# Expert stage of an encoder block on one Trainium2 core: two landing buffers for the raw u, each load asked for half a pair ahead

**Trace summary.** The page is one execution under the profiler, slowest core; times in us unless marked ns, Lnnn a source line. Parts: engine busy times, 40 slices in busy tenths (PEclk is TensorE's granted clock), DMA queues, the critical chain, the costliest instruction groups (busy, mean ns, idle before and its releaser), DMA issues. The chain is left out here.

```text
span 5382.7 us, 69055 instructions
## 1 busy us (share of the span) xinstructions
PE 4569.1 (85%) x23172; PEld 3724.8 (69%) x23172; DVE 3662.7 (68%) x7429; ACT 1526.6 (28%) x2729; POOL 2223.2 (41%) x1840
## 2 busy tenths in 40 slices
PE   7999996655699889867288699999999899999998
PEld 6888885444344477555167588888888788888887
DVE  2000001786577523589988689899899898999998
ACT  3111100555477521111077222222222222222121
POOL 3222211454244211144466454454455554554553
PEclk9999998677799999988689799999999999999999
DMA  4222211100411143100047888888888888888887
GB/s 131 88 79 88 79 58 53 47 19 10 168 59 52 65 169 110 51 28 28 8 148 226 332 305 305 303 313 307 302 312 307 304 305 305 310 301 306 306 305 278
DMA packets 376377, 978.51 MB, mean 182 GB/s; under 512 B 31096, under 2 KB 155800, under 8 KB 375960
## 3 DMA queue, kind: packets, MB, share of 16 engines
q0 software_dynamic: 156416, 575.12, 29.3%
q1 hardware_dynamic: 218688, 397.83, 22.2%
q10 hardware_dynamic: 1152, 4.19, 0.2%
HBM read 858.96 MB, written 116.75 MB: 181 GB/s over the span
## 5 line engine op out<-in xcount | busy, mean ns | idle before, releaser
L2364 PE MATMUL e_ph<-e_x,e_u 128*128 128x384 f32 x6144 | 1220.7, 340 | 61.9 <-DVE e_x L2429 52.5
L2364 PEld LDWEIGHTS e_ph<-e_x,e_u 128*128 128x128 f32 x6144 | 1106.9, 191 | 153.7 <-POOL e_u L2337 41.7
L2386 PE MATMUL e_po<-e_v,e_w 128*128 128x512 f32 x3840 | 1019.0, 401 | 156.6 <-DVE e_w L2450 144.6
L2386 PEld LDWEIGHTS e_po<-e_v,e_w 128*128 128x128 f32 x3840 | 714.1, 190 | 305.6 <-issue 176.2
L2344 POOL DMA_INDIRECT e_row<-in_v_exp,expert_tok x512 | 607.0, 1185 | 581.6 <-DVE e_tok L2489 527.5
L2344 POOL DMA_INDIRECT e_row<-in_u_rows,expert_tok x512 | 595.5, 1163 | 569.8 <-DVE e_row L2478 522.9
L324 PE MATMUL proj_acc<-xn,w_tile 128*128 128x512 f32 (+1 forms) x3456 | 677.6, 358 | 4.3 <-POOL w_tile L354 4.3
L2489 DVE SCALAR_TENSOR_TENSOR e_tok<-e_row,e_slot,e_tok 128x1024 f32<-128x1024 f32 x512 | 649.7, 1274 | 6.1 <-DMA e_tok<-h_tok_dram 6.1
L324 PEld LDWEIGHTS proj_acc<-xn,w_tile 128*128 128x128 f32 x3456 | 575.0, 188 | 106.8 <-POOL w_tile L354 4.5
L2478 DVE SCALAR_TENSOR_TENSOR e_row<-e_row,e_tok 128x1024 f32<-128x1024 f32 x512 | 619.0, 1213 | 6.2 <-DMA e_row<-in_u_rows,expert_tok 6.0
L284 DVE COPY proj_out<-proj_acc 128x1280 f32<-128x1280 f32 x25 | 37.3, 1492 | 659.2 <-PE proj_acc L324 646.1
(11 more groups left out here) (314 smaller groups left out, 6729.9 us busy)
## 6 DMA issues: line engine op xcount, KB each, us to landing
e_u_raw<-in_u_exp SPq DMA_DIRECT2D x128, 512.0 KB, 6.6
e_v_raw<-in_v_exp SPq DMA_DIRECT2D x128, 512.0 KB, 5.0
gates_dram<-g_out SPq DMA_DIRECT2D x6, 8192.0 KB, 30.3
e_g<-gates_dram SPq DMA_DIRECT2D x128, 384.0 KB, 6.7
feat_dram<-proj_out POOLq DMA_DIRECT2D x50, 640.0 KB, 5.9
w_raw<-in_w_feat SPq DMA_DIRECT2D x50, 512.0 KB, 4.9
raw<-feat_dram SPq DMA_DIRECT2D x22, 640.0 KB, 6.2
mx_gate<-feat_dram SPq DMA_DIRECT2D x16, 640.0 KB, 4.0
```

The costliest lines, as they stand in the source:

```text
L2364: ins = nc.tensor.matmul(ph[q % 2][:, 0:tn], u[b][j][:, kk, :], xs[m][:, kk, t0:t0 + tn], start=(i == 0), stop=(i == 3 * DC - 1))
L2386: ins = nc.tensor.matmul(out, w[b][j][:, blk * P:(blk + 1) * P], v[2 * odd + b][m][:, half * HALF:(half + 1) * HALF], start=(n == 0 and (f ...
```

**Timings so far.**

- median of three runs: 5388.15 us (5385.07 to 5392.02)
- the profiled execution, its own time: 5384.37 us
- its span, first to last instruction: 5382.7 us
- DVE busy over the span: 3662.7 us (68%)
- PE busy over the span: 4569.1 us (85%)
- ACT, POOL busy: 1526.6 us, 2223.2 us
- `experts`: first load asked for at: 2973.1 us of the span

**Reference program.**

```
xn   = RMSNorm(x);  proj = xn @ W_in
h    = x + W_out( sigmoid(g_ssd) * SSD(xn) + sigmoid(g_attn) * DiffAttention(xn) )
y    = h + PEER(RMSNorm(h))
PEER: per token and head, 16 of 128*128 one-neuron experts are picked by product keys;
      out = sum over the picked experts of gate * gelu(x . u[expert]) * v[expert]
```

**Change tried.**

`e_u_raw` becomes two buffers with a semaphore each, one for even and one for odd groups, and SP's list is put in a new order: the load of group 2p+3 goes out as soon as `rest_u` has read the odd group 2p+1, before the loads of v; the load of group 2p+4 goes out when `rest_u` has read the even group 2p+2, where before the load of 2p+3 stood. At the stage's start the load of group 1 no longer waits for group 0. ACT's and DVE's lists keep their order. To make room (512 KB), the three constant tables are freed ahead of the stage, for which `expert_tok` and `gate_tok` are allocated first; in `project` the buffer `x_sq` (a result that nobody reads) is laid into the output buffer `out[0]`, which ACT writes later in its own list.

```diff
-        x_sq = sb("x_sq", [P, D])
+        x_sq = out[0][:, 0:D]
...
-        u_raw, v_raw = sb("e_u_raw", [P, DC * P]), sb("e_v_raw", [P, D])
+        u_raw, v_raw = [sb(f"e_u_raw{b}", [P, DC * P]) for b in range(2)], sb("e_v_raw", [P, D])
...
-                load_u(0)
+                load_u(0, 0)
...
-                sp.wait_ge(u_lo, 1)
-                load_u(1)
+                load_u(1, 1)
                 load_v(0)
...
-                def ahead(p, first=False):
-
+                sp.wait_ge(u_lo, 1)
+                load_u(2, 0)
+
+                def ahead(p, first=False, more=True):
+
+                    sp.wait_ge(u_lo, 2 * p + 2)
+                    load_u(2 * p + 3, 1)
                     if not first:
                         sp.wait_ge(v_lo, 2 * p + 1)
                         load_v(2 * p + 1)
-                    sp.wait_ge(u_lo, 2 * p + 2)
-                    load_u(2 * p + 2)
                     sp.wait_ge(v_lo, 2 * p + 2)
                     load_v(2 * p + 2)
                     sp.wait_ge(wt_done, NQ * p + 3)
                     load_g(2 * p + 2, 0)
-                    sp.wait_ge(u_lo, 2 * p + 3)
-                    load_u(2 * p + 3)
+                    if more:
+                        sp.wait_ge(u_lo, 2 * p + 3)
+                        load_u(2 * p + 4, 0)
                     sp.wait_ge(wt_done, NQ * p + 4)
                     load_g(2 * p + 3, 1)
...
-                def split_u(k, b):
-                    act.wait_ge(u_in, 16 * (k + 1))
-                    nc.scalar.activation(whole(u[b][0]), u_raw[:], ACT.Copy).then_inc(u_hi, 1)
+                def split_u(b, n):
+                    act.wait_ge(u_in[b], 16 * n)
+                    nc.scalar.activation(whole(u[b][0]), u_raw[b][:], ACT.Copy).then_inc(u_hi, 1)
...
                         if s == 1 and more:
-                            split_u(2 * p + 2 + b, b)
+                            split_u(b, p + 2)
```

More of the change, by code:

```diff
@@ L192, in square @@
                         act.wait_ge(rc_done, n - 1)
-                    nc.scalar.activation(x_sq[:], x_in[b][:], ACT.Square, accum_out=ms[:, b:b + 1]).then_inc(sq_done, 1)
+                    nc.scalar.activation(x_sq, x_in[b][:], ACT.Square, accum_out=ms[:, b:b + 1]).then_inc(sq_done, 1)
                 square(0)
@@ L2200, in experts @@
         h_in = [sem(f"e_h_in{s}") for s in range(2)]
-        u_in, v_in = sem("e_u_in"), sem("e_v_in")
+        u_in, v_in = [sem(f"e_u_in{b}") for b in range(2)], sem("e_v_in")
         g_in = [sem(f"e_g_in{b}") for b in range(2)]
@@ L2217, in _, with load_u @@
             def _(sp):
-                def load_u(k):
-                    sp.dma_start(u_raw[:], u_exp[bass.ds(k, 1)].rearrange("a p n -> (a p) n")).then_inc(u_in, 16)
+                def load_u(k, b):
+                    sp.dma_start(u_raw[b][:], u_exp[bass.ds(k, 1)].rearrange("a p n -> (a p) n")).then_inc(u_in[b], 16)
                 def load_v(k):
@@ L2263, in _ @@
                 sp.dma_start(tok[:], h_tok[0:GT, :].rearrange("(c p) n -> p c n", p=P)).then_inc(tok_in, 16)
-                with sp.Fori(TURN, PAIRS - 1) as p:
+                with sp.Fori(TURN, PAIRS - 2) as p:
                     ahead(p)
+                ahead(PAIRS - 2, more=False)
                 sp.wait_ge(v_lo, 2 * PAIRS - 1)
@@ L2311, in _ @@
                     act.dma_start(landing[k], xn2_feat[k * P:(k + 1) * P, GT:]).then_inc(x_in[k], 16)
-                split_u(0, 0)
+                split_u(0, 1)
                 for k in range(DC):
@@ L2336, in rest_u @@
                     pool.wait_ge(u_hi, k + 1)
-                    nc.gpsimd.tensor_tensor(whole(u[b][1]), u_raw[:], whole(u[b][0]).bitcast(F32), ALU.subtract).then_inc(u_lo, 1)
+                    nc.gpsimd.tensor_tensor(whole(u[b][1]), u_raw[b][:], whole(u[b][0]).bitcast(F32), ALU.subtract).then_inc(u_lo, 1)
                 def fetch(r):
@@ L2455, in rest_u @@
                     dve.wait_ge(u_hi, k + 1)
-                    nc.vector.tensor_tensor(whole(u[b][1]), u_raw[:], whole(u[b][0]).bitcast(F32), ALU.subtract).then_inc(u_lo, 1)
+                    nc.vector.tensor_tensor(whole(u[b][1]), u_raw[b][:], whole(u[b][0]).bitcast(F32), ALU.subtract).then_inc(u_lo, 1)
                 def rest_v(p, odd, b):
@@ L2608, in encoder_block @@
     with ExitStack() as ctx:
[L2609 to L2616, removed]
         expert_tok = ctx.enter_context(nc.sbuf_tensor("expert_tok", [P, GB, KEYS], U32))
         gate_tok = ctx.enter_context(nc.sbuf_tensor("gate_tok", [P, GB, KEYS], F32))
-        with nc.sbuf_tensor("xn2", [P, DC, T], F32) as xn2, nc.sbuf_tensor("wo", [P, DC, D], F32) as wo:
-            mix(nc, c, feat, yn_feat, o_feat, a["w_ssd"], a["w_attn"], a["w_out"], wo, xn2)
+        with ExitStack() as front:
+            c = constants(nc, front)
+            project(nc, c, a["x"], a["gain1"], a["w_feat"], a["w_v"], a["w_dt"], feat, v_tok, dt_tok)
             c.end_stage()
-            route(nc, c, a["x"], wo, a["gain2"], xn2, a["w_q"], a["keys"], h_tok, hn_tok, routed, xn2_feat, expert_tok, gate_tok)
+            ssd(nc, c, feat, dt_tok, a["conv_w"], a["conv_b"], a["vec32"], a["d_col"], a["ssd_gain"], yn_feat)
             c.end_stage()
-        spread_gates(nc, c, routed, gates)
-        c.end_stage()
+            attention(nc, c, feat, v_tok, a["rel_bias"], a["bucket_hot"], a["q_gain"], a["k_gain"], a["lam_vecs"],
+                      a["sub_gain"], o_feat)
+            c.end_stage()
+            with nc.sbuf_tensor("xn2", [P, DC, T], F32) as xn2, nc.sbuf_tensor("wo", [P, DC, D], F32) as wo:
+                mix(nc, c, feat, yn_feat, o_feat, a["w_ssd"], a["w_attn"], a["w_out"], wo, xn2)
+                c.end_stage()
+                route(nc, c, a["x"], wo, a["gain2"], xn2, a["w_q"], a["keys"], h_tok, hn_tok, routed, xn2_feat, expert_tok, gate_tok)
+                c.end_stage()
+            spread_gates(nc, c, routed, gates)
+            c.end_stage()
         experts(nc, c, xn2_feat, h_tok, hn_tok, gates, a["gain2_row"], expert_tok, gate_tok, a["u_exp"], a["v_exp"], a["u_rows"], y)
```

**After the run.** The kernel now needs 3.6% less time.

The change takes **5195.03 us** (median of 4 runs, 5190.72 to 5202.18) against 5388.56 (median of 4). The ratio is 0.9641, 95% interval 0.9629 to 0.9653: 3.6% faster, where 5194 us had been forecast. The profiled execution has a span of 5195.0 us against 5382.7 before.

A forecast was written before the change was run, and what follows sets the result against it. A loop through DVE, the odd u's load, ACT's copy and w was taken to set the period. 5384.4 - 212.0 + 19 - 1 = 5190.4 us, plus 3.8 for the median, gave 5194 us; range 5165 to 5285.

The forecast's parts named there:

- Nothing of the stall is left at this place, and 212.0 us go.: Expert stage: DVE's wait for the rounded w from ACT, behind the late odd u, disappears, 212.0 us less.
- The odd v: Expert stage: v lands after 5.6 us instead of 4.6, so DVE waits 0.3 us in each of 62 periods, +19 us.
- the pause: During the old stall no rows are requested, so v met nearly empty queues and took 4.6 us; the change ends this.
- DVE's own work: Expert stage: DVE needs 33.50 us per period with its small gaps, the 36.85 us period less the 3.35 us wait.
- the near tie: Expert stage: the floors of DVE (33.50 us) and PE (33.36 us) per period are 0.14 us apart.
- PE's floor: Expert stage: PE's matmuls need 33.36 us per period, twelve units of 2.78 us.
- PE becomes the bound: Rival, expert stage: with slow restarts PE needs 34.1 us per period, 5213 us in all; chance 0.16.
- PE's clock: Expert stage: some clock comes back as PE idles less, but DVE gains nothing: 0, at worst a few us.
- The start of the stage: The load of group 1 goes out about 4.5 us sooner into full DMA engines: 0 to -4.5 us, taken as -1.
- The DMA is crowded: Rival, expert stage: v takes 6.8 us, DVE waits 1.5 us per period, 93 us instead of 19, 5268 us; chance 0.22.
- The range: Whole kernel: the time should lie between 5165 and 5285 us 8 times in 10.
- the first rival: Expert stage: crowded DMA makes v late, 5268 us, up to 5285 with 2.0 us of wait; chance 0.22.

The follow-up runs named there:

- u_late: The change with both landing buffers kept, but each u asked for at the old moment: 5388.98 us, ratio 0.9996 to the kernel before.
- room_only: The kernel before with only the change's allocation (constants freed, `x_sq` in `out[0]`, one u buffer): 5390.39 us, ratio 0.9998 to the kernel before.
- w_ahead: The kernel before, one u buffer, with ACT's copy of u put behind its w copy: 5296.89 us, ratio 0.9826 to the kernel before.
- v_first: The change, but SP asks for the v of group 2p+1 ahead of the u of group 2p+3: 5181.75 us, ratio 0.9613 to the kernel before.
- dve_light: The change with DVE's dot products and blends over half of each row: 5166.04 us, ratio 0.9583 to the kernel before.
- vv_first: The change, but the u of group 2p+3 is asked for after both loads of v: 5173.79 us, ratio 0.9598 to the kernel before.
- pe_light: The change with 8 of PE's 168 matmuls of a period left out: 5187.81 us, ratio 0.9626 to the kernel before.
- after_again: The change itself once more, for comparison on the same chip: 5190.33 us, ratio 0.9629 to the kernel before.

**Why the prediction was right, step by step.**

- **"Nothing of the stall is left at this place, and 212.0 us go."** 210.8 did. `u_late` and `room_only` show that it was the earlier request and not the buffer or the addresses, and `w_ahead` that the path was the one described.
- **The odd v, +19 us (0.3 us in each of 62 periods).** It is 13.1 us (14.2 less 1.1), in 25 waits rather than in every period, since v lands now in time and now later (6.4 us at 3423.38). The reason that carried the weight was wrong, though. "It was so short for a reason that the change takes away", namely the pause: `v_first` has no pause either and waits only 2.8 us. What counted was the 3 us head start of the u in the same queue, named there second, and thought small by the 1.3 us that its bytes need. That the size came out near is luck in good part: 5.6 us had been chosen between 4.6 and 8.0 for both reasons together, it happened to be the measured median, and neither reason had been priced by itself.
- **DVE's own work, 33.50 us.** A little too high. Periods without any wait are 33.31 to 33.33 us in the first half of the stage and 33.40 to 33.42 in the second; the period of 36.85 us from which the 3.35 was taken was one between others of 36.3 to 37.3. Since the sum took the wait off the whole time and didn't build it from periods, this didn't enter it. But it moved the near tie: in the first half of the stage DVE's floor is at PE's 33.36 or a little under it, in the second 0.05 us above.
- **PE's floor, 33.36 us.** Confirmed by `dve_light` to a few hundredths: `vv_first`, on the other chip, runs at 33.32 us through most of the first half with PE busy for all of it (1010.00 of 1010 us). "PE becomes the bound" is not what happened in the change, as `pe_light` shows, but it is where the next gains end: in the first half of `vv_first` PE has no idle time and the period is the same 33.32 us as the change has where DVE waits for nothing.
- **PE's clock, 0.** As said: the granted clock went from 0.99 to 1.00 in the windows, and DVE's waits add up to the difference of the spans within 0.3 us without a term for it.
- **The start of the stage, -1 us.** 0. ACT takes up the second u 19.7 us after the first load was asked for before and 19.8 us after it now, though it is asked for at 3.9 instead of 8.2 us. The DMA engines were full from 2977 us on (share 1.02 to 1.03 in the kernel before, 1.02 to 1.04 from 2980.7 after), and the v of group 0, which stands behind that u in SP's list, moved forward with it.
- **"The DMA is crowded" (0.22, 5268 us)** didn't occur: at 336 GB/s over the stage there was room. As to the figure of about 358 GB/s for a core's share of HBM (the Trainium skill, DMA: Bandwidth & Descriptors, first table): 6 us from 3418 to 3424 moved 398 GB/s after the change, and the four stretches of 4 us from 2977 to 2993 moved 408 to 413 before it, so the higher rate holds for 16 us at least. Over the halves of the stage no run here moved more than 341, so none tests it there.
- **The range.** That the first rival "with its neighbours up to 2.0 us of wait reaches 5285" is added up wrongly: 62 x 2.0 = 124 us on 5194 - 19 = 5175 is 5299. The measured time lies far from that end.
- **What lay outside the sum:** two late rows (3.6 us), 3.1 us more at the load of tokens, and the later start of the stage (3.6 us). `after_again` has no such late rows, and its median is 4.7 us lower.
- **How near it is, and by what luck.** From one profiled execution to the other the forecast was -194.0 us, and -187.7 was measured. The 10.3 us outside the sum were offset by 5.9 us that the wait for v did not take. The median of the change then lay 1.6 us under its profiled execution, where the forecast had put it 3.8 above. That 5194 and 5195.03 agree within about 1 us says less than the two main terms do.

The window from 3418 to 3424:

```profile
3418.00:3424.00 6.00, 6.00 (x32) 5.43 (x32) 6.00 (x10) 1.00 (x2) 1.95 (x2) 1.00 1.02 398
```

**What to carry to other kernels.**

When a late transfer stalls an engine, look who stands behind it in the list of the engine that takes it up: here an exchange of two instructions on ScalarE gave 95 us where the second buffer with well placed requests gave 217. In this kernel the second buffer was worth only the earlier request that it permits (`u_late`: nothing), and the earliest request was not the best one: going out ahead of v on the same queue, it made v late (13.4 us of waits against 2.8). Price a removed wait by what the next bound leaves of it, and measure the engines' floors by periods that have no wait in them.

**What had not been expected of the hardware.**

A load of 512 KB that goes out 3 us ahead of another of its size on SP's queue still delays it, though its bytes need only 1.3 us at the 408 GB/s of the earlier trace rows. The DMA engines carry the indirect row loads meanwhile; in the period shown v took 6.4 us, where it took 4.6 in the one of the earlier trace rows. How the queues share the engines was not measured by itself. And at the start of the stage, where the DMA engines are already full (share 1.02), a request that went out 4.3 us earlier brought its data no sooner (19.8 us after the first load instead of 19.7).
